# Norm sums of a residual taken from strip sums of x x, x z and z z

### Which function is being tuned?

```
y = hybrid_mixer(h, ...) -> (...) @ w_out
x = x + g_m * rmsnorm(y, mix_post_w)
h = rmsnorm(x, ffn_pre_w) * (1 + sc_f) + sh_f
y = conv_ffn(h, w_up, ffn_conv_w, w_down)
```

### What does the change do?

- out2's strips 0 to 2: VectorE takes, behind each strip's z, the sum of x z over the strip for each token half (cross_sum), and ScalarE one strip later the sum of z z (z_sq). x x by strips is there already (the sums MIX2 of in2's norm). At group 3 of the last strip VectorE joins these sums (squares_early).
- Last strip: the same for strip 3 by token halves. sum_var forms the mean square of the new residual from the three sums and r, so it no longer waits for squares of the new residual (outer_squares is gone).
- The residual of half 0 is still added in two pieces of 1024 columns, sum_var(0) between them; the reciprocal root of half 0 then signals f0_ready. ScalarE waits for it within evac(..., 0) and scales half 0 of xr into xn by strips (scale_first; two there, one after half 1, one in norm_start).
- The residual of half 1 is added by chunks; the last three of its chunks are added inside norm_start, just ahead of the scaling of that chunk (up2_scale). VectorE scales half 1 only. turn_normed for up2 also waits for ScalarE's x0_scaled.
- keep_running for up2 issues 14 fillers in place of 26.

The core of the diff:

```
             VectorE, to_mixed(layer, i, s, ps, t), last strip:
+                last_mean(POST2, t)
+                V.tensor_tensor(z1[:, t, c], ps[:, t, :], gain_row, ALU.mult).then_inc(S["z_made"], 1)
+                rstd(POST2, t)
+                wait("z_made")
...
+                if t == 0:
+                    add_post(0, slice(0, D // 2))
+                    sum_var(0)
+                    add_post(0, slice(D // 2, D))
+                    wait("std_made")
+                    V.reciprocal(rstd_of(FFN2, 0), deviation(FFN2, 0)).then_inc(S["f0_ready"], 1)
+                else:
+                    add_post(1, chunk_cols(0))
+                    sum_var(1)
+                    add_post(1, chunk_cols(1))
+                    rstd(FFN2, 1)
...
+            def up2_scale(q):
+                if q > 1:
+                    add_post(1, chunk_cols(q))
+                V.tensor_scalar(xn[:, 1, chunk_cols(q)], xr[:, 1, chunk_cols(q)], rstd_of(FFN2, 1), None, ALU.mult)\
+                    .then_inc(S["xn_made"], 1)
...
+            def sum_var(t):
+                r = rstd_of(POST2, t)
+                zz, xz, xx = (stat[:, m, 8 + t:9 + t] for m in (Z_Z, X_Z, X_X))
+                steps.mark(V.scalar_tensor_tensor(xz, part(X_Z, t, 3), 2.0 / D, xz, ALU.mult, ALU.add))
+                wait("z_sq")
+                steps.do(V.scalar_tensor_tensor(zz, part(Z_Z, t, 3), 1.0 / D, zz, ALU.mult, ALU.add))
+                steps.do(V.scalar_tensor_tensor(xz, zz, r, xz, ALU.mult, ALU.add))
+                steps.do(V.scalar_tensor_tensor(xx, xz, r, xx, ALU.mult, ALU.add))
+                V.tensor_scalar(deviation(FFN2, t), xx, EPS, None, ALU.max).then_inc(S["var_made"], 1)
...
             ScalarE:
+            def out2_squares(layer, i, s, t):
+                y_squares(layer, i, s, t)
+                if t is None:
+                    return
+                wait("z_made")
+                half_squares(Z_Z, t, 3, z1[:, t, strip_cols(3)], "z_sq", xn[:, :, strip_cols(3)])
+                std(FFN2, t)
+                if t == 0:
+                    wait("f0_ready")
+                    for k in range(2):
+                        scale_first(k)
+                else:
+                    scale_first(2)
+            stream("out2", side=out2_side, evac=out2_squares)
+            up2_opening = norm_start("up2", scale_f, shift_f, "out2", between=lambda: scale_first(3))
...
             TensorE:
+                if name == "up2":
+                    pe.wait_ge(S["x0_scaled"], (1, 1, 2, 3, 4)[q])
...
-            keep_running("up2", 26)
+            keep_running("up2", 14)
```

More of the change, by code:

```diff
@@ L314, in two_block_kernel @@
     gain_row_0 = half[:, 0:2, :].rearrange("p a n -> p (a n)")
-    IN1, FFN1, PLE, MIX2, POST2, FFN2, POSTF = range(7)
+    IN1, FFN1, PLE, MIX2, POST2, FFN2, POSTF, Z_Z, X_Z, X_X = range(10)
+    cross_out = half[:, 0:2, :].rearrange("p a n -> p (a n)")
     def part(m, t, k):
@@ L366, in two_block_kernel @@
         conv_made gelu_made h2_made h2_hi p_turned p_hi p_ready
-        c_y r_silu g_lr g_pre g_ln g_arg g_decay g_qk g_score g_merged g_out g_sq g_o g_ss g_var g_std g_y
+        z_made z_sq f0_ready x0_scaled c_y r_silu g_lr g_pre g_ln g_arg g_decay g_qk g_score g_merged g_out g_sq g_o g_ss g_var g_std g_y
         embedded mixed res_made stored dve_step act_step""".split()
@@ L654, in post_squares @@
                 return evac
[L656 to L660, removed]
             def late_hi(name):
@@ L695, in norm_hi, with norm_start @@
                 ins.then_inc(S["hn_hi"], 1)
-            def norm_start(name, gain, shift, after):
+            def norm_start(name, gain, shift, after, between=None):
                 norm_hi(name, gain, shift, 0)
                 norm_hi(name, gain, shift, 1)
+                if between:
+                    between()
                 late_hi(after)
@@ L1049, in out2_side, with scale_first @@
                     preload(ACT.Sqrt)
[L1050 to L1057, removed]
+                if n and j == 3:
+                    act.wait_ge(evac_done, 2 + layers["out2"].n0 + n)
+                    for t in range(2):
+                        ins = nc.scalar.activation(xn[:, t, strip_cols(n - 1)], z1[:, t, strip_cols(n - 1)], ACT.Square,
+                                                   accum_out=part(Z_Z, t, n - 1))
+                    ins.then_inc(S["z_sq"], 1)
+            y_squares = post_squares(POST2, 2)
+            def scale_first(k):
+                nc.scalar.activation(xn[:, 0, strip_cols(k)], xr[:, 0, strip_cols(k)], ACT.Copy, scale=rstd_of(FFN2, 0))\
+                    .then_inc(S["x0_scaled"], 1)
+            def out2_squares(layer, i, s, t):
[13 more added lines that the diff above has]
+            up2_opening = norm_start("up2", scale_f, shift_f, "out2", between=lambda: scale_first(3))
             up2_piece = hidden(ACT.Silu, 4, layers["up1"].pairs)
@@ L1204, in rstd, with norm_start @@
                 steps.do(V.reciprocal(rstd_of(m, t), deviation(m, t)))
-            def norm_start(name, gain, shift, after):
+            def norm_start(name, gain, shift, after, scale_with=None):
                 def scale(q):
+                    if scale_with:
+                        scale_with(q)
+                        return
                     c, n = sum(NORM_CHUNKS[:q]), NORM_CHUNKS[q]
@@ L1230, in lo @@
                     ins.then_inc(S["x_ready"], 1)
-                m = {"in2": MIX2, "up2": FFN2}[name]
+                m = MIX2
                 for q in range(3):
@@ L1755, in to_post, with chunk_cols, add_post @@
                 return evac
[L1758 to L1762, removed]
+            def chunk_cols(q):
+                c, n = sum(NORM_CHUNKS[:q]), NORM_CHUNKS[q]
+                return slice(c * P, (c + n) * P)
+            def add_post(t, c):
+                steps.do(V.scalar_tensor_tensor(xr[:, t, c], z1[:, t, c], rstd_of(POST2, t), xr[:, t, c], ALU.mult, ALU.add))
@@ new lines, in cross_sum, with squares_early @@
+            def cross_sum(t, k):
+                c = strip_cols(k)
+                return V.scalar_tensor_tensor(cross_out, z1[:, t, c], 1.0, xr[:, t, c], ALU.mult, ALU.mult, accum_out=part(X_Z, t, k))
+            def squares_early():
+                wait("z_sq", 3)
+                steps.do(V.tensor_reduce(mean_part(Z_Z), parts(Z_Z, 0, 3), AX_X, ALU.add))
+                steps.mark(V.tensor_scalar(mean_part(Z_Z), mean_part(Z_Z), 1.0 / D, None, ALU.mult))
+                steps.do(V.tensor_reduce(mean_part(X_Z), parts(X_Z, 0, 3), AX_X, ALU.add))
+                steps.mark(V.tensor_scalar(mean_part(X_Z), mean_part(X_Z), 2.0 / D, None, ALU.mult))
+                steps.do(V.tensor_reduce(mean_part(X_X), parts(MIX2, 0, 4), AX_X, ALU.add))
+                steps.do(V.tensor_scalar(mean_part(X_X), mean_part(X_X), 1.0 / D, EPS, ALU.mult, ALU.add))
@@ new lines, in to_mixed @@
+            def to_mixed(layer, i, s, ps, t):
+                k = 2 * i + s
+                c = strip_cols(k)
+                if t is None:
+                    wait("gain_row_loaded", 16)
+                    wait("y_sq", 2)
+                    V.tensor_tensor(z1[:, :, c], ps[:, 0:2, :], over_tokens(gain_row), ALU.mult).then_inc(evac_done, 1)
+                    dve.wait_ge(evac_done, 2 + layer.n0 + k + 1)
+                    for u in range(2):
+                        steps.do(cross_sum(u, k))
+                    if k == 2:
+                        early_mean(POST2)
+                    return
+                if t == 0:
+                    wait("gain_row_loaded", 16)
+                wait("y_sq")
+                last_mean(POST2, t)
+                V.tensor_tensor(z1[:, t, c], ps[:, t, :], gain_row, ALU.mult).then_inc(S["z_made"], 1)
+                rstd(POST2, t)
+                wait("z_made")
+                if t == 0:
+                    steps.mark(cross_sum(t, k))
+                else:
+                    cross_sum(t, k).then_inc(evac_done, 1)
+                    dve.wait_ge(evac_done, 2 + layer.end)
+                if t == 0:
+                    add_post(0, slice(0, D // 2))
[3 more added lines that the diff above has]
+                    V.reciprocal(rstd_of(FFN2, 0), deviation(FFN2, 0)).then_inc(S["f0_ready"], 1)
+                else:
+                    add_post(1, chunk_cols(0))
+                    sum_var(1)
+                    add_post(1, chunk_cols(1))
+                    rstd(FFN2, 1)
@@ new lines, in out2_side @@
+            def out2_side(n, j):
+                if (n, j) == (3, 3):
+                    squares_early()
+            def up2_scale(q):
[3 more added lines that the diff above has]
+                    .then_inc(S["xn_made"], 1)
+            stream("out2", to_mixed, side=out2_side)
+            up2_opening = norm_start("up2", scale_f, shift_f, "out2", up2_scale)
```

2 lines of the change are left out of this document (1 added, 1 removed).

### Where does the old version spend its time?

One profiled execution on the slowest core, in us unless ns is written; L12 is line 12 of the kernel. 1 busy time (PEld: TensorE's weight loads), 2 busy tenths in 40 slices (PEclk: granted clock), 3 DMA queues, 4 the chain that ended last, 5 costly groups with the idle time before them and its releaser, 6 DMA issues.

```text
span 2433.3 us, 35084 instructions
## 1 busy us (share of the span) xinstructions
PE 2419.4 (99%) x12856; PEld 2085.0 (86%) x12856; DVE 1782.3 (73%) x2397; ACT 1161.6 (48%) x1349; POOL 123.9 (5%) x230
## 2 busy tenths in 40 slices
PE   9999999999999999999999999999999999999998
PEld 7888888888888888888888888888888888888887
DVE  5788786688898997677656777756777777777644
ACT  6554455444444444444445545455544444444443
POOL 0000000000000010011002000000000000000000
PEclk9999999999999999999999999999999999999999
DMA  8887775688888887899764555565666666668765
GB/s 266 264 254 253 236 219 186 206 280 290 276 282 291 270 285 269 268 313 313 267 195 138 173 168 163 172 203 157 196 189 188 182 194 185 189 189 273 255 196 166
DMA packets 260929, 551.20 MB, mean 227 GB/s; under 512 B 17216, under 2 KB 18544, under 8 KB 260704
## 3 DMA queue, kind: packets, MB, share of 16 engines
q1 hardware_dynamic: 229344, 442.55, 57.4%
q0 software_dynamic: 28096, 102.82, 13.4%
q10 hardware_dynamic: 3392, 4.50, 0.6%
HBM read 547.68 MB, written 2.13 MB: 226 GB/s over the span
## 4 chain that ended last, share of the span: by engine, by line
PE 97%; DVE 1%; DMA 1%; ACT 0%; issue 0%; SPq 0%; DVEq 0%; POOLq 0%; ACTq 0%
PE PS L1889 36%; PE PS L1896 19%; PE PS L1844 13%; PE PS L1845 13%; PE PS L1846 13%; PE PS L2200 1%; DMA mod_w<-in_w_mod_rows 1%; PE PS L1882 1%; DMA xr<-in_x 0%; PE PS L1947 0%; DVE xr L1726 0%; PE PS L1958 0%; PE PS L1933 0%; PE PS L1967 0%; PE PS L1966 0%; PE PS L1965 0%
## 5 line engine op out<-in xcount | busy, mean ns | idle before, releaser
L590 ACT ACTIVATE w_hi<-w_raw 128x1024 fp32r<-128x1024 f32 x832 | 880.7, 1060 | 1083.9 <-PE PS L1896 552.3
L1112 DVE TENSOR_TENSOR w_lo<-w_raw,w_hi 128x1024 fp32r<-128x1024 f32 x832 | 1015.6, 1225 | 496.5 <-ACT w_hi L590 482.2
L1889 PE MATMUL PS<-xs,w_hi 128*128 128x512 f32 x3792 | 942.7, 393 | 0.0
L1889 PEld LDWEIGHTS PS<-xs,w_hi 128*128 128x128 f32 x3792 | 685.6, 189 | 126.1 <-DVE up_rstd L1471 0.4
L1896 PEld LDWEIGHTS PS<-xs,w_lo 128*128 128x128 f32 x3840 | 515.9, 191 | 32.5
L1896 PE MATMUL PS<-xs,w_lo 128*128 128x256 f32 x3840 | 526.5, 282 | 0.0
L1844 PE MATMUL PS<-w_hi,hs 128*128 128x512 f32 x704 | 274.2, 389 | 0.0
L1846 PE MATMUL PS<-w_hi,hs 128*128 128x512 f32 x704 | 273.9, 389 | 0.0
L1845 PE MATMUL PS<-w_lo,hs 128*128 128x512 f32 x704 | 273.9, 389 | 0.0
L1092 DVE SCALAR_TENSOR_TENSOR mod_w<-mod_w,c_row 128x1024 f32<-128x1024 f32 x192 | 234.3, 1220 | 19.9 <-DMA mod_w<-in_w_mod_rows 19.5
L1844 PE MATMUL PS<-w_hi,xs 128*128 128x512 f32 x564 | 221.5, 393 | 0.0
(11 more groups left out here) (303 smaller groups left out, 1387.8 us busy)
## 6 DMA issues: line engine op xcount, KB each, us to landing
w_raw<-in_w_up SPq DMA_DIRECT2D x352, 512.0 KB, 4.5
w_raw<-in_w_in SPq DMA_DIRECT2D x208, 512.0 KB, 4.2
mod_w<-in_w_mod_rows POOLq DMA_DIRECT2D x192, 512.0 KB, 6.3
w_raw<-in_w_down SPq DMA_DIRECT2D x176, 512.0 KB, 5.0
w_raw<-in_w_out SPq DMA_DIRECT2D x64, 512.0 KB, 4.2
w_raw<-in_w_ple_gate SPq DMA_DIRECT2D x32, 512.0 KB, 4.6
xr<-in_x SPq DMA_DIRECT2D x4, 512.0 KB, 8.7
w_raw<-in_w_ple_proj SPq DMA_DIRECT2D x4, 512.0 KB, 4.4
```

Of the source, the lines that this page charges most:

```text
L590: nc.scalar.activation(w_hi[:, slot, :, :], w_raw[:, slot, :, :], ACT.Copy).then_inc(hi_made, 1)
L1112: V.tensor_tensor(w_lo[:, slot, :, :], w_raw[:, slot, :, :], w_hi[:, slot, :, :].bitcast(F32), ALU.subtract).then_inc(lo_made, 1)
L1889: ins = M(PS[:, bank + b, :], w_hi[:, slot, k, b * P:(b + 1) * P], x(cs[k]), start=begin and k == 0, stop=end and k == GK - 1)
```

### How long did it take before?

| | us |
|---|---|
| median of 3 runs | 2433.44 (2433.04 to 2434.7) |
| the profiled execution | 2434.95 |
| its span on the core | 2433.3 |
| TensorE busy | 2419.4 (99%) |
| VectorE busy | 1782.3 (73%) |
| ScalarE busy | 1161.6 (48%) |

### What happened to the run time?

New time over old: 1.0017, so close to no change.

The changed kernel takes 2438.12 us (median of 21 runs, 2436.28 to 2440.09) against 2434.34 (21 runs, 2432.84 to 2434.96) for the kernel before: a ratio of 1.0017, interval 1.0011 to 1.0023. That is 3.8 us by the medians and 4.1 by the means (2438.01 and 2433.88): a small loss, whose interval lies above 1. The profiled execution took 2436.31 us (span 2434.7); it is the second shortest of the 21, so what its trace shows of the clock is the cheap end.

The account below looks back on a forecast made before the run. The prediction took TensorE, busy 99% of the span, as the bound, with only the out2-up2 seam able to move the end. +2.0 and +1.6 made +3.6 us, so 2433.44 became 2437.0, eight-in-ten range 2434.3 to 2439.4.

Parts of the forecast that it names:

- Half 1's chain: Out2-up2 seam: from half 1's square through its scalings, 8.0 us before and 6.0 after, 2.0 us shorter.
- Its start: Out2-up2 seam: ScalarE, held by f0_ready, two scalings and three weight copies, squares half 1 4.0 us later.
- Term 1: Out2-up2 seam: later start and shorter chain of half 1 together, +2.0 us (bounds +1.3 to +2.8).
- Term 2: Out2-up2 seam: TensorE idles 5.9 us with fewer fillers and its clock drops, +1.6 us (bounds 0.7 and 3.1).
- Nothing else costs: Out2 strips and behind the seam: added sums, squares, residual pieces and later raw loads are covered, costing nothing.
- The rule on two-source operations: VectorE's x z sum: priced at 0.7 us for 512 columns; the skill's half throughput would give 2437.6 in total.
- (a): Rival at the seam: ScalarE is not held, the 2.0 us become a gain, 2431.4 to 2433.0; chance 0.07.
- (b): Rival at the seam: the clock stays down longer, term 2 is 3.1 us, giving 2438.6; chance 0.16.
- (c): Rival at the seam: low clock lies wholly in idle and waiting time, term 2 is 0, 2435.4; chance 0.08.

Follow-up runs that it names:

- e3: Changed kernel, ScalarE's f0_ready wait, half-0 root and first two scalings behind its weight copies, VectorE's two w_lo behind the third scaling, 20 up2 fillers: 2431.36 us.
- e1: Changed kernel with 38 fillers at up2 in place of 14, nothing else: 2435.76 us, ratio 1.0008.
- e5: Changed kernel with 38 up2 fillers and VectorE's two w_lo moved behind the third scaling, ScalarE's order kept: 2437.22 us, ratio 1.0011.
- E2: Changed kernel with ScalarE's f0_ready wait, half-0 root and first two scalings moved from ahead of its three weight copies, 28 up2 fillers: 2433.12 us.
- e7: Kernel before with 22 fillers at in2 in place of 15, nothing else: 2433.52 us, ratio 0.9997.
- e8: e3 with 22 fillers at in2: 2431.30 us, ratio 0.9989.

### Why was the prediction right?

The forecast was 2437.0 from a base of 2433.44, +3.6 us; measured are 2438.12 from a base of 2434.34, +3.8 (+4.1 by the means). The mechanism held at each step; the first term was mis-sized by half a microsecond. That the medians agree to 0.2 us is partly luck, since each falls where the shares of in2's two groups put it.

- **Half 1's chain is 2.0 us shorter from its start.** From its square to the end of the third scaling it takes 6.17 us after (1686.58 to 1692.75), forecast 6.0, so it is 1.85 us shorter than the 8.02 before; e3 has 1.83. The other 0.29 of e3's 2.12 is an earlier start that the prediction did not see: it read 1684.19 as the moment the products end, but ScalarE was still in its third copy (from 1683.24, about 1.04 us), and with nothing in front it squares 0.20 behind the fillers' start, not 0.49.
- **Its start is 4.0 us late.** Measured 4.32 (4.81 against 0.49). Half 0's chain was forecast to end 0.55 behind the fillers' start and ended at 0.69; a scaling of 512 columns was priced at 0.53 by a plain square, and two with a per-token factor take 1.33 us together. Term 1 was thus 4.32 - 1.85 = 2.47, which e1 measures as 2.46, not 2.0; it lies inside its bounds. It was also expected that VectorE would be no later than ScalarE; e5 confirms that.
- **Term 2, 1.6 us.** The idle time was 6.35 instead of 5.9 and the clock was low at the first turn. The profiled execution lost 0.85. Over all runs the median is 3.8 up, 1.3 more than term 1, and the mean 4.1 up, 1.7 more; the mean of e1 is 2.0 above its kernel before, which would leave 2.2 for the clock. The shares of in2's two groups blur all three, so 1.6 is a fair size for what varies, and I can't give it more sharply. That the clock fell in each run is likely from the mean granted clock of the whole execution: 0.996 to 0.998 in all 21 runs, 0.999 or 1.000 in all 11 of e1. The runs of the changed kernel spread over 3.8 us, those with full fillers (e1) over 1.6, about the 1.5 of in2; the rest is up2's clock, by some 2 us from run to run.
- **Nothing else costs.** The sums in strips 0 to 2, the six small sums, the later raw loads and the added pieces behind the first product: the distance from first product to third block of turns is 5.84 us before and after, and the seam's +3.31 accounts for the lowest times (+3.4). From 1600 to the fillers TensorE shows no idle time in out2.
- **The rule on two-source operations.** The x z sum took 0.69 us for 512 columns and 0.08 for its read, the price taken. The Trainium skill's halved throughput (Vector Engine (DVE) Microarchitecture Reference, Points that are easy to get wrong) does not show: doubled, it would be 1.4, and a plain TENSOR_TENSOR of the same size takes 0.68 (L1833).
- **Rivals.** (a) gave its gain to a ScalarE that isn't held. E2 shows that this alone is level with the kernel before, since VectorE, with half 0's chain and two w_lo in front, is then late; only with both freed (e3) does it come, at 2430.8 to 2433.1. (b), a clock loss of 3.1 us, fits the slowest run: an upper-group 2434.5 plus 2.5 plus 3.1 is 2440.1, and 2440.09 was measured, but no trace shows that run. (c), a free drop, occurred in no run: it asks for +2.0, or +2.46 with the measured term 1, and the lowest time is 3.4 up.

### What carries over to other kernels?

Before a short step with a wait is written into an engine's list, look at what stands behind it that is ready and at who waits for that: here a root on one column, and a wait for a flag, ahead of three weight copies cost more than the shortened chain gave. When one engine of such a chain is freed, ask what the next one has in front of it; the gain came only when both were. And set fillers by where the first real work stands in a trace of the new order, not by where it is hoped to be: too many within the idle time cost nothing, too few cost the clock.

### What did the runs show of the hardware?

- The same 2.01 us of idling before in2 is followed by the low clock in four of eight profiles and not in the other four. By the two groups of times, 1.5 us apart, it is about half of the executions (17 of 33 on one chip). After 0.45 us both profiles show the full clock, and none of the 22 runs has an upper-group time (e7, e8).
- In the trace of the kernel before, the clock fell at in2 not while TensorE idled but some 1.5 us into its turns (1292.18, falling near 1293.7).
- Once low at up2, the clock stayed so for 6.8 to 6.9 us in the two profiles that show it, after 4.06 us of idling as after 6.35; at in2 after 2.01 us it was low for about 3.4 us (0.50 from 1294 to 1297, 0.82 in the quarter of a microsecond from 1293.5 and 0.86 in that from 1297.0). In these two the shorter idling cost more (2.24 against 0.85 us), since less of the low stretch was spent waiting.
- A ScalarE scaling of 512 columns by a per-partition factor takes 0.70 to 0.74 us where a square with a sum, also from SBUF, takes 0.61 to 0.63 (L635 in the earlier trace rows, L640).
